# Attention heads taken in pairs on the two halves of the array, with the softmax sums applied after the weighing

## What was changed

Two heads of a pair are now taken together. The 24 units are visited as 12 steps of two units, an even and an odd head at the same third of the queries. The score matmuls of the two heads alternate, one in rows 0 to 63 of the array, the other in rows 64 to 127; the weighing matmuls alternate between the two column halves. The score scratch of two slots holds the two heads of one step. The bias addition works with the negated sum and the minimum, so its result is the negated maximum, and the exponential takes a scale of -1. The probabilities are not divided any more: the sums are widened to 64 columns a head, turned by three matmuls a pair, copied out, inverted, and multiplied into the weighed values. VectorE copies the first four of the five turned pieces and ScalarE the last; before, ScalarE copied three and VectorE two. Four biases are loaded ahead of the stage instead of two, the bias ring has six slots instead of four, and the ring stage's weights are loaded and split before its tokens, spaced between the biases.

```diff
-FIRST_BIAS = 2
+FIRST_BIAS = 4
...
-                sp.dma_start(first_bias[:, n], bias[0, n]).then_inc(bias_loaded, 16)
+                sp.dma_start(first_bias[:, n], bias[n % 2, n // 2]).then_inc(bias_loaded, 16)
...
-    LOAD_AT, DT_AT, X_AT, W_AT = 5, 9, 10, 14
+    LOAD_AT, DT_AT, W_AT, X_AT = 7, 3, 4, 10
     UNITS = HEADS * NCH
     PAIRS = HEADS // 2
-    RING_B, RING_P = 4, 6
-    FIRST_PART = 3
+    RING_B, RING_P = 6, 5
+    FIRST_PART = 4
+    SUMS_AT = CH
     PARTS = (slice(0, FIRST_PART), slice(FIRST_PART, REACH))
-    LAG_TURN, LAG_PV = 3, 4
-
-    LAG_PUT = 3 * NCH + LAG_PV - 1
+    STEPS = UNITS // 2
+    LAG_TURN = 1
+    LAG_PV = NCH + LAG_TURN
...
         prob = sb("prob", [P, RING_P, KT])
-        probT = sb("probT", [P, 2, NKC, NCH, CH])
-        top = sb("top", [P, RING_P])
+        probT = sb("probT", [P, 4, NKC, NCH, CH])
         neg_top = sb("neg_top", [P, RING_P])
         total = sb("total", [P, UNITS])
-        inv = sb("inv", [P, UNITS])
+        wide = sb("wide", [P, NCH, 2, HEAD])
+        sums = sb("sums", [P, OWN])
...
+        def head_time(n):
+
+            j, at = divmod(n, 2 * NCH)
+            return 2 * j + at % 2, at // 2
+
         def place(n, part):
 
-            h, t = divmod(n, NCH)
-            return probT[0:KC, h % 2, t + part.start:t + part.stop, t]
+            h, t = head_time(n)
+            return probT[0:KC, h % 4, t + part.start:t + part.stop, t]
...
                 if n == LOAD_AT:
                     sp.dma_start(norm1[:], cols["norm1"]).then_inc(norm_loaded, 16)
                     sp.dma_start(dt_raw[:], w_dt).then_inc(dtw_loaded, 16)
+                j, odd = divmod(n - LOAD_AT - 1, 2)
+                if 0 <= j < FIRST_W and not odd:
+                    sp.dma_start(w_raw[:, j], w_ssm[j]).then_inc(w_loaded[j], 16)
+                part = n - LOAD_AT - 1 - 2 * FIRST_W
+                if part == 0:
                     sp.wait_ge(topped, FIRST_BIAS)
-                part = n - LOAD_AT
                 if 0 <= part < len(X_PARTS):
                     sp.dma_start(x_first[:, X_PARTS[part]], x_ring[0][:, X_PARTS[part]]).then_inc(first_loaded[part], 16)
-                j = part - len(X_PARTS)
-                if 0 <= j < FIRST_W:
-                    sp.dma_start(w_raw[:, j], w_ssm[j]).then_inc(w_loaded[j], 16)
...
-                dve.wait_ge(scored, n + 1)
+                dve.wait_ge(scored, n // 2 + 1)
                 wait(dve, p_turned, n - RING_P + 1)
                 dve.tensor_tensor_reduce(prob[0:CH, n % RING_P], ps_s[0:CH, n % 2, SCORES], bias_at(n),
-                                         1.0, LOWEST, ALU.add, ALU.max, top[0:CH, n % RING_P:n % RING_P + 1]).then_inc(topped, 1)
-                dve.wait_ge(topped, n + 1)
-                c = slice(n % RING_P, n % RING_P + 1)
-                dve.tensor_scalar(neg_top[0:CH, c], top[0:CH, c], -1.0, None, ALU.mult).then_inc(negated, 1)
-
-            def norm(n):
-                dve.wait_ge(exped, n + 1)
-                dve.reciprocal(inv[0:CH, n:n + 1], total[0:CH, n:n + 1]).then_inc(inverted, 1)
-                dve.wait_ge(inverted, n + 1)
-                p = prob[0:CH, n % RING_P]
-                dve.tensor_scalar(p, p, inv[0:CH, n:n + 1], None, ALU.mult).then_inc(scaled, 1)
+                                         -1.0, HIGHEST, ALU.add, ALU.min, neg_top[0:CH, n % RING_P:n % RING_P + 1]).then_inc(topped, 1)
+
+            def widen(s):
+                dve.wait_ge(exped, 2 * (s + 1))
+                wait(dve, p_turned, 2 * NCH * (s // NCH))
+                dve.tensor_copy(wide[0:CH, s % NCH], total[0:CH, 2 * s:2 * s + 2].unsqueeze(2).broadcast_to([CH, 2, HEAD]))                    .then_inc(widened, 1)
+
+            def invert(j):
+                dve.wait_ge(sums_out, j + 1)
+                dve.reciprocal(sums[:], sums[:]).then_inc(inverted, 1)
 
             def out_p(n):
                 dve.wait_ge(p_turned, n + 1)
-                wait(dve, weighed, n // NCH - 1)
-                dve.tensor_copy(place(n, PARTS[1]), turned_part(PARTS[1])).then_inc(p_out[1], 1)
+                wait(dve, weighed, n // (2 * NCH) - 1)
+                dve.tensor_copy(place(n, PARTS[0]), turned_part(PARTS[0])).then_inc(p_out[0], 1)
 
             def put(j):
-                dve.wait_ge(weighed, 2 * (j + 1))
-                dve.tensor_copy(mix[:, j], ps_o[:, j % 2, 0:OWN]).then_inc(mixed, 1)
-
-            for n in range(UNITS + LAG_PV):
-                if n < UNITS:
-                    add_bias(n)
-                if 0 <= n - LAG_TURN < UNITS:
-                    out_p(n - LAG_TURN)
-                if 0 <= n - 1 < UNITS:
-                    norm(n - 1)
-                if n >= LAG_PUT and (n - LAG_PUT) % (2 * NCH) == 0:
-                    put((n - LAG_PUT) // (2 * NCH))
+                dve.wait_ge(weighed, j + 1)
+                dve.wait_ge(inverted, j + 1)
+                dve.tensor_tensor(mix[:, j], ps_o[:, j % 2, 0:OWN], sums[:], ALU.mult).then_inc(mixed, 1)
+
+            for s in range(STEPS + LAG_TURN):
+                if s < STEPS:
+                    add_bias(2 * s)
+                if s >= LAG_TURN:
+                    out_p(2 * (s - LAG_TURN))
+                    widen(s - LAG_TURN)
+                if s < STEPS:
+                    add_bias(2 * s + 1)
+                if s >= LAG_PV and (s - LAG_PV) % NCH == NCH - 1:
+                    put((s - LAG_PV) // NCH)
+                if s >= LAG_TURN:
+                    out_p(2 * (s - LAG_TURN) + 1)
+                if s >= LAG_PV and (s - LAG_PV) % NCH == 0:
+                    invert((s - LAG_PV) // NCH)
+            invert(PAIRS - 1)
...
-                act.wait_ge(negated, n + 1)
+                act.wait_ge(topped, n + 1)
                 p = prob[0:CH, n % RING_P]
-                act.activation(p, p, ACT.Exp, bias=neg_top[0:CH, n % RING_P:n % RING_P + 1], accum_out=total[0:CH, n:n + 1]) \
+                act.activation(p, p, ACT.Exp, scale=-1.0, bias=neg_top[0:CH, n % RING_P:n % RING_P + 1], accum_out=total[0:CH, n:n + 1]) \
                    .then_inc(exped, 1)
 
             def out_p(n):
                 act.wait_ge(p_turned, n + 1)
-                wait(act, weighed, n // NCH - 1)
-                act.copy(place(n, PARTS[0]), turned_part(PARTS[0])).then_inc(p_out[0], 1)
+                wait(act, weighed, n // (2 * NCH) - 1)
+                act.copy(place(n, PARTS[1]), turned_part(PARTS[1])).then_inc(p_out[1], 1)
+                j, last = divmod(n + 1, 2 * NCH)
+                if last == 0:
+                    wait(act, mixed, j - 1)
+                    act.copy(sums[:], ps_p[:, 1, SUMS_AT:SUMS_AT + OWN]).then_inc(sums_out, 1)
...
-            for n in range(UNITS + LAG_TURN):
-                if n >= LAG_TURN:
-                    out_p(n - LAG_TURN)
-                if n < UNITS:
-                    exp(n)
-                if n == DT_AT:
+            for s in range(max(STEPS + LAG_TURN, X_AT + len(X_PARTS))):
+                turning = 0 <= s - LAG_TURN < STEPS
+                if turning:
+                    out_p(2 * (s - LAG_TURN))
+                if s < STEPS:
+                    exp(2 * s)
+                    exp(2 * s + 1)
+                if turning:
+                    out_p(2 * (s - LAG_TURN) + 1)
+                if s == DT_AT:
                     dt_high()
-                if 0 <= n - X_AT < len(X_PARTS):
-                    x_high(n - X_AT)
-                if 0 <= n - W_AT < len(W_HALVES):
-                    w_high(n - W_AT)
+                if 0 <= s - X_AT < len(X_PARTS):
+                    x_high(s - X_AT)
+                if 0 <= s - W_AT < len(W_HALVES):
+                    w_high(s - W_AT)
...
+            gain_dt()
+            gain(0)
+            dt_low()
+            gain(1)
+            w_low(0)
+            gain(2)
+            w_low(1)
+            w_low(2)
+            for part in range(len(X_PARTS)):
+                x_low(part)
...
-            def scores(n):
-                h, t = divmod(n, NCH)
-                part, j = slice(HEAD * (h % 2), HEAD * (h % 2) + HEAD), h // 2
+            def scores(s):
+
+                wait(pe, topped, 2 * s)
+                h, t = head_time(2 * s)
+                parts, j = (slice(0, HEAD), slice(HEAD, 2 * HEAD)), h // 2
                 q = slice(t * CH, (t + 1) * CH)
-                wait(pe, topped, n - 1)
-                for half in range(2):
-                    at = HALVES[half]
+                for at in HALVES:
                     k = slice(t * KC + at.start - SCORES.start, t * KC + at.stop - SCORES.start)
-                    last = split_products(pe, ps_s[0:CH, n % 2, at], q_hi[part, j, q], q_lo[part, j, q],
-                                          k_hi[part, j, k], k_lo[part, j, k], True, True)
+                    for i, (qs, ks) in enumerate(((q_hi, k_hi), (q_hi, k_lo), (q_lo, k_hi))):
+                        for e, part in enumerate(parts):
```

(85 more changed lines are left out.)

## The computation

```python
s = jnp.einsum('bqhd,brqchd->bhqrc', q_r, k_win).astype(jnp.float32)
...
s = s + bias.transpose(0, 2, 1, 3)[None]
p = jax.nn.softmax(s.reshape(bsz, H, GRID_W, wr * WIN_COLS), axis=-1)
p = p.reshape(bsz, H, GRID_W, wr, WIN_COLS).astype(v.dtype)
return jnp.einsum('bhqrc,brqchd->bqhd', p, v_win)
```

## Baseline

| | |
|---|---|
| median of 3 runs | 837.98 us (836.73 to 838.91) |
| the profiled execution's own time | 830.15 us |
| its span, slowest core | 828.4 us (cores 815.3 to 828.4) |
| mean granted TensorE clock, that core | 0.932 |
| TensorE busy, matmuls | 759.5 us, 92% |
| VectorE busy | 469.7 us, 57% |
| ScalarE busy | 342.6 us, 41% |
| GpSimd busy | 236.1 us, 29% |
| attention stage on that core | about 155 to 237 us |

### Profiler output for the unedited kernel

One profiled execution on the slowest core, in us unless ns is written; L12 is line 12 of the kernel. 1 busy time (PEld: TensorE's weight loads), 2 busy tenths in 40 slices (PEclk: granted clock), 3 DMA queues, 4 the chain that ended last, 5 costly groups with the idle time before them and its releaser, 6 DMA issues. The chain is left out here.

```text
span 828.4 us, 11323 instructions; the slowest of 8 cores (815.3 to 828.4 us)
## 1 busy us (share of the span) xinstructions
PE 759.5 (92%) x4371; PEld 685.6 (83%) x4371; DVE 469.7 (57%) x850; ACT 342.6 (41%) x527; POOL 236.1 (29%) x176
## 2 busy tenths in 40 slices
PE   3969999999979799999998599979999999999996
PEld 2948987766659699999998377679999999999895
DVE  6666320447749776866868675656555455533131
ACT  5346440426535354553453344356343433322120
POOL 3475330025206363844432363200110111000000
PEclk9869999759999989999999589989999999999988
DMA  8712200363136110200000530033444444425642
GB/s 247 219 51 77 78 1 0 89 195 105 51 114 197 44 52 18 70 1 1 2 1 1 164 127 4 1 127 130 151 152 129 135 146 148 126 59 144 151 97 57
DMA packets 27228, 75.79 MB, mean 91 GB/s; under 512 B 4002, under 2 KB 10374, under 8 KB 26536
## 3 DMA queue, kind: packets, MB, share of 16 engines
q1 hardware_dynamic: 27176, 75.08, 29.9%
HBM read 73.66 MB, written 1.40 MB: 91 GB/s over the span
## 5 line engine op out<-in xcount | busy, mean ns | idle before, releaser
L2069 DVE TENSOR_TENSOR first_w_lo<-first_w_raw,first_w_hi 128x1024 fp32r<-128x1024 f32 (+1 forms) x52 | 61.8, 1194 | 98.2 <-ACT first_w_hi L2022 98.2
L1170 DVE SCALAR_TENSOR_TENSOR conv<-r_ps,r_conv_w,conv 128x342 f32<-128x342 f32 x152 | 86.6, 572 | 7.7 <-ACT conv L1069 3.6
L85 PE MATMUL f_ps<-f_x_hi,first_w_hi 128*128 128x342 f32 x264 | 84.7, 321 | 0.0
L86 PE MATMUL f_ps<-f_x_lo,first_w_hi 128*128 128x342 f32 x264 | 84.5, 320 | 0.0
L87 PE MATMUL f_ps<-f_x_hi,first_w_lo 128*128 128x342 f32 x264 | 83.9, 318 | 0.0
L2022 ACT CAST first_w_hi<-first_w_raw 128x1024 fp32r<-128x1024 f32 (+1 forms) x52 | 52.7, 1018 | 63.7 <-DMA first_w_raw<-w_down_dram 32.1
L2137 POOL TENSOR_TENSOR f_hid_lo<-mix,f_hid_hi 128x342 fp32r<-128x342 f32 x22 | 20.3, 925 | 173.3 <-ACT f_hid_hi L2037 173.3
L86 PEld LDWEIGHTS f_ps<-f_x_lo,first_w_hi 128*128 128x128 f32 x264 | 50.0, 189 | 0.1
L87 PEld LDWEIGHTS f_ps<-f_x_hi,first_w_lo 128*128 128x128 f32 x264 | 49.8, 189 | 0.0
L85 PEld LDWEIGHTS f_ps<-f_x_hi,first_w_hi 128*128 128x128 f32 x264 | 49.5, 188 | 0.1
L85 PE MATMUL f_ps<-f_hid_hi,first_w_hi 128*128 128x342 f32 x132 | 44.5, 337 | 5.4 <-DVE first_w_lo L2069 5.4
(11 more groups left out here) (320 smaller groups left out, 2290.9 us busy)
## 6 DMA issues: line engine op xcount, KB each, us to landing
first_w_raw<-w_up_dram SPq DMA_DIRECT2D x33, 512.0 KB, 3.7
first_w_raw<-w_pre_dram SPq DMA_DIRECT2D x16, 512.0 KB, 3.8
first_w_raw<-w_down_dram SPq DMA_DIRECT2D x12, 512.0 KB, 7.0
a_bias<-bias_dram SPq DMA_DIRECT2D x22, 262.7 KB
l_w_raw<-w_up_dram SPq DMA_DIRECT2D x11, 512.0 KB, 3.5
r_x_odd<-x_ring_dram SPq DMA_DIRECT2D x3, 1384.0 KB, 7.1
first_w_raw<-w_ssm_dram SPq DMA_DIRECT2D x8, 512.0 KB, 7.1
first_w_raw<-w_out_dram SPq DMA_DIRECT2D x6, 512.0 KB, 6.4
```

Source lines behind the costliest of these rows:

```text
L85: pe.matmul(out, w_hi, x_hi, start=first, stop=False, skip_group_check=shared)
L86: pe.matmul(out, w_hi, x_lo, start=False, stop=False, skip_group_check=shared)
L1170: dve.scalar_tensor_tensor(conv[:, j], conv_bank(i, j)[:, k:k + OWN], conv_w[:, j, k:k + 1], conv[:, j], ALU.mult, ALU.add).then_inc(tap_s ...
L2069: dve.tensor_tensor(w_lo[r][:, c], w_raw[r][:, c], w_hi[r][:, c].bitcast(F32), ALU.subtract).then_inc(w_lo_done, 1)
```

## On the chip

The edit saved 2.5% of the run time.

The changed kernel takes 817.6 us (median of 4 executions, 812.94 to 822.38), the kernel before 838.25 us in the same comparison; the ratio is 0.9747, with a 95% interval of 0.9695 to 0.98, so a gain of 17 to 26 us. The profiled execution took 822.38 us.

What follows compares the result with a forecast made beforehand. TensorE was taken to pace the attention stage, with VectorE alike after the change. The stage shrinks from 80 to about 56 us; of those 24 us, 22 count: 838 - 22 = 816 us, range 805 to 831.

Steps and rivals of the forecast that it cites:

- That the halves overlap: Attention stage, TensorE: two heads' alternating matmuls overlap; a unit's scores fall from about 0.85 to 0.45 us, weighing 1.05 to 0.55.
- took 24 us off the stage and kept 22: Attention stage shrinks from 80 to about 56 us; some gain lost to late bias loads and next-stage work in the tail.
- The step at full clock: Attention stage at full clock: a pair of units takes 3.5 us, against 6.5 us at half clock.
- VectorE's extra work for a pair of heads: Attention stage, VectorE: widening, a reciprocal and a product for each pair of heads, about 0.3 us within 1.75 us.
- a further wait: Attention stage: both score buffers belong to one pair, so the next pair's scores wait for both bias additions.
- The end of the stage: Attention stage's tail: the last pair's turning and weighing take 5 us.
- The low-clock stretch: Attention stage at clock 0.50: stays about 28 us but holds some 11 units instead of 6; the other 13 take 23 us.
- The later application of the sums: Attention stage, VectorE: loses the 0.69 us scaling, negation and reciprocal (0.15 each), gains per-pair work; 1.75 us a unit.
- The way to the other side: Attention stage: halves do not overlap, TensorE keeps its work and gains three matmuls a pair; 843 us, slower given 0.05.
- the idle time that the forecast feared: Attention stage without overlap: scores held back by both bias additions leave TensorE idle, 0.3 us a pair or more.

## Review

### Why the time came out near the forecast, and which steps were off

**The main cause.** The changed kernel is faster because the matmuls of two heads, each filling half of the array, run side by side. Before, six score matmuls of one head started 0.13 us apart; after, two start at once at the same distance, and two units mostly take 3.9 to 5.1 us at full clock against 5.3 to 5.7. With turns of the whole array put between the two heads' matmuls, and the rest of the change kept, 24 score matmuls of one kind, 346 ns each in either kernel, filled TensorE for 8.3 us in place of 4.2, the attention stage went from 64.7 back to 78.5 us (79.2 before) and the kernel to 842.8 us, no faster than the kernel before on that chip (835.0 and 845.7). Cores that ran equally long at half clock, within the reading, say the same: two cores with 23.6 us of it took 78.7 us before, two with 24.3 and 24.4 us took 67.5 and 67.7 after. So some 11 of the 14.5 us come at an unchanged clock; the rest seems to go with less time at half clock, 20.4 us in the median against 26.9 before and 26.7 with the halves kept apart. Why the clock was low for less time stays open.

**That the halves overlap** was assumed, with no row for it, and held. The Trainium skill, "TensorEngine Tiling (Array Packing)", Key Properties, states that different tiles can load and multiply in parallel; the pairs in the trace agree.

**The time came out close (816 forecast, 817.6 measured) by luck: two errors of opposite sign.** The forecast took 24 us off the stage and kept 22. The stage gave 14.5. The rest of the measured 20.6 us (838.25 - 817.6) lies elsewhere: the stretch from the end of attention to the first turned convolution of the ring stage went from 55.5 to 54.3 us (medians of 53.0 to 54.1 in six variants of the changed kernel, which have the new loads too), and what is left, some 5 us, is no larger than the scatter of the later stages, whose median in the two profiled executions was even 3.7 us longer after (538.0 against 534.3). Which part of it belongs to the change stays open; the interval begins at 17 us.

**The step at full clock was sized at 3.5 us for two units and measured 3.9 to 5.1.** The term that was mis-sized is VectorE's extra work for a pair of heads, put at 0.3 us a unit.
```profile
188.15 2.36 POOL L822 TENSOR_TENSOR first_w_lo<-first_w_raw,first_w_hi 128x1024 fp32r<-128x1024 f32 x1 [7.80 <-ACT first_w_hi L781]
189.06 1.52 DVE L719 COPY a_wide<-a_total 114x128 f32<-114x128 f32 x1
```

But VectorE's sum was not the whole of it. With the reciprocals made on the narrow sums (1.9 us in place of 9.1) the stage shrank by 1.7 us only. The forecast named a further wait, that of the next pair's scores for both bias additions, but gave it no time: its 3.5 us are just twice VectorE's 1.75. By the program, one score buffer for each head of a pair makes a ring of waits (scores, both bias additions, and the next scores; a turn, its copy, the next turn) in which each late member holds the others. At full clock both TensorE (7.72 of 10 us) and VectorE (9.01) have gaps. No run gave the pairs more buffers, so how much of the 3.9 to 5.1 us is this ring stays open.

**The end of the stage was put at 5 us** after the last two units' step of 3.5, so 8.5 us from the start of the last scores. To the start of the last write the cores took 13.1 us in the median (64.7 - 51.6), against 11.3 before (79.2 - 67.9). With 4.1 us more ahead of the last scores (51.6 against 28 + 19.5) this makes up the 8.7 us by which the stage was longer than the 56 us forecast. Much of the end is the turning of the last pair and then 28 records of weighing matmuls that nothing else can hide; they took 3.11 us at full clock, but on three cores the clock had fallen again by then, and they took 4.87 us on the slowest one:

```profile
221.03 4.87 PE L876 MATMUL a_ps_o<-a_probT,v 118*64 118x342 f32 x28 [0.73 <-DVE a_probT L728]
```

**The low-clock stretch** was to stay 28 us long and hold 11 units instead of 6. It did not stay. The slowest core of each kernel, before (core 4) and after (core 1):

```profile
156.20:186.90 30.70, 30.70 (x106) 21.41 (x105) 16.31 (x52) 10.25 (x25) 4.22 (x4) 0.50 0.63 193
```

```profile
159.80:180.30 20.50, 17.62 (x95) 13.64 (x97) 11.54 (x27) 9.36 (x27) 4.60 (x4) 0.50 0.60 189
```

By the end of this stretch TensorE had begun the scores of ten units and turned about seven in both kernels: after, it held no more units but was 10.2 us shorter. On core 1 a second fall of the clock took 10.2 us near the end (214.4 to 224.6 us). Nor does the forecast's own sum close: at its 6.5 us for two units the 28 us hold 8.6 units and not 11, the other 15.4 take 27 us and not 23, and the stage comes to 60 us and not 56. A step of two units at half clock measured 4.8 us, or 6.1 with weighing in it.

**The later application of the sums** was counted as relief, VectorE at 1.75 us a unit and no longer in TensorE's way. It is none. With the probabilities scaled as before and the pairs kept, the stage took 63.3 us against 64.7; with the halves apart, 75.4 against 78.5. It costs 1.4 to 3.1 us of the stage.

**The way to the other side** (halves that do not overlap, 843 us, so 5 us slower than before) did not come about. The kernel with the overlap taken away took 842.8 us, but where the kernel before took 835.0 and 845.7, so the nearness of the two figures says nothing. Its stage took 78.5 us against 79.2 before, and TensorE was busy for 10.00 of 10 us: the idle time that the forecast feared did not come, though in that run each head's scores waited for one bias addition and not for both.

### What to carry to other kernels

Where TensorE is the limit and a matmul fills at most 64 rows or 64 columns of the array, give two independent ones to the two halves before anything is saved on the other engines: here that was worth 12 to 14 us of a stage of 79. Then size the engine that comes next from a measured duration of each new operation, since a reciprocal of 342 columns cost as much as three bias additions, and with the widening it took back 15.3 of the 20.4 us that the dropped scaling had saved on VectorE. Where buffers tie two units together, an engine's sum is only a lower bound, and the wait that ends last in such a step tells more.

### What the runs showed of the hardware

- Matmuls of the other row half did not wait for those ahead of them in the program: with three matmuls of the even head ahead of the odd head's first, all twelve still started in pairs within 0.78 us. The Trainium skill, "TensorE: Matmul & The Clock Gate", Part 3, What overlaps and what doesn't, has matmuls start and end strictly in program order; this trace differs, and the trace decides. With a full-array turn between them they ran one after the other: the scores of the two heads then started 1.62 us apart (201.43 and 203.05).
- A reciprocal of 128x342 takes 2.28 us on VectorE, 4.5 times a product of the same shape (0.51 us); one of 114x2 takes 0.16 us.
- The granted clock fell to 0.50 a second time within the stage, each time after a stretch in which TensorE had pauses: before, on cores 5 and 7 (busy 3.14 and 3.37 of the 5 us ahead of it), after, on six of the eight cores (2.6 to 3.3 of the 5 us), on cores 1, 3 and 5 near the end of the stage. Cores 0 and 4 had as long pauses after (2.54 of 5 us) and kept the full clock, so the pauses alone do not tell.
